# The LRU block's units in another order, wide square roots, and a later VectorE eviction

**Profiler page.** How to read it: one execution, slowest core, us unless ns; L and a number is a source line. 1 busy time by engine, 2 the same in 40 slices (tenths; PEclk the granted TensorE clock), 3 DMA queues, 4 the chain that set the end, 5 groups by cost and what they waited for, 6 DMA issues and landing times.

```text
span 2468.8 us, 53954 instructions; the slowest of 8 cores (2449.6 to 2468.8 us)
## 1 busy us (share of the span) xinstructions
PE 2118.0 (86%) x19237; PEld 1262.8 (51%) x19344; DVE 1115.5 (45%) x2408; ACT 1782.6 (72%) x2302; POOL 356.3 (14%) x270
## 2 busy tenths in 40 slices
PE   4758877968787888877999999999999999999697
PEld 0545452625344454535665556556565665666343
DVE  1464757566666677674224223242523333132321
ACT  1344756665757577665999989999999999999211
POOL 0211313122120313130200100000000000000143
PEclk8789998989899999988999999999999999999899
DMA  8654433434242526224602002020201002002285
GB/s 268 142 186 102 122 67 93 86 83 95 77 108 62 121 65 133 72 79 171 156 6 100 21 6 100 4 83 6 83 4 63 26 4 83 6 8 57 64 230 171
DMA packets 180025, 210.73 MB, mean 85 GB/s; under 512 B 77234, under 2 KB 138930, under 8 KB 176564
## 3 DMA queue, kind: packets, MB, share of 16 engines
q1 hardware_dynamic: 129508, 164.24, 21.3%
q0 software_dynamic: 50256, 43.03, 9.5%
HBM read 165.13 MB, written 62.05 MB: 92 GB/s over the span
## 4 chain that ended last, share of the span: by engine, by line
PE 48%; ACT 20%; DVE 15%; issue 11%; DMA 4%; DVEq 1%; POOL 1%; ACTq 0%; SPq 0%; POOLq 0%
PE psum L1466 17%; ACT arena L988 12%; PE psum L1447 10%; PE psum L1281 7%; PE psum L1513 6%; PE psum L1341 3%; DVE arena L1143 2%; ACT arena L971 2%; PE psum L1389 2%; ACT arena L979 1%; ACT arena L964 1%; DVE arena L1166 1%; DMA arena<-w_ada 1%; DMA g_d<-arena 1%; PE psum L1288 1%
## 5 line engine op out<-in xcount | busy, mean ns | idle before, releaser
L988 ACT ACTIVATE arena<-psum 128x1024 bf16<-128x1024 f32 (+1 forms) x1184 | 1088.8, 1065 | 51.5 <-PE psum L1447 49.7
L1466 PE MATMUL psum<-arena 128*128 128x129 bf16 x9344 | 726.9, 222 | 3.4 <-DVE arena L1191 3.4
L1466 PEld LDWEIGHTS psum<-arena 128*128 128x128 bf16 x9344 | 533.4, 98 | 255.1 <-issue 253.1
L1447 PE MATMUL psum<-arena 64*128 64x512 bf16 (+1 forms) x2368 | 462.6, 381 | 39.2 <-ACT arena L988 32.5
L1281 PE MATMUL psum<-arena 128*128 128x512 bf16 x1731 | 424.3, 393 | 41.5 <-ACT arena L931 12.1
L1281 PEld LDWEIGHTS psum<-arena 128*128 128x128 bf16 x1792 | 176.6, 101 | 261.4 <-issue 84.4
L1191 DVE COPY arena<-psum 128x387 f32<-128x387 f32 (+1 forms) x120 | 54.4, 509 | 527.7 <-PE psum L1466 527.7
L1341 PEld LDWEIGHTS psum<-arena 128*128 128x128 bf16 x3840 | 238.7, 102 | 35.4 <-issue 19.3
L1341 PE MATMUL psum<-arena 128*128 128x128 bf16 x3840 | 247.0, 227 | 10.9 <-ACT arena L919 4.2
L1447 PEld LDWEIGHTS psum<-arena 64*128 64x128 bf16 x2368 | 136.1, 93 | 191.7 <-issue 78.1
L815 POOL TENSOR_TENSOR arena<-arena 128x512 bf16<-128x512 f32 x96 | 135.5, 1413 | 422.9 <-DVE arena L1089 381.7
(11 more groups left out here) (131 smaller groups left out, 1946.7 us busy)
## 6 DMA issues: line engine op xcount, KB each, us to landing
arena<-xs SPq DMA_DIRECT2D x48, 512.0 KB, 6.1
arena<-rope_cos SPq DMA_DIRECT2D x64, 256.0 KB, 3.1
arena<-rope_ssin SPq DMA_DIRECT2D x64, 256.0 KB, 3.8
arena<-w_ada POOLq DMA_DIRECT2D x12, 1024.0 KB, 9.7
v_d<-arena SPq DMA_DIRECT2D x80, 130.0 KB, 2.6
kT_d<-arena SPq DMA_DIRECT2D x80, 128.0 KB, 3.0
g_d<-arena SPq DMA_DIRECT2D x40, 256.0 KB, 2.7
mix_d<-arena SPq DMA_DIRECT2D x80, 128.0 KB, 1.9
```

What stands on the lines that cost most here:

```text
L988: e.activation(out=Et[n % NE][:, :, 0:nq], in_=psum[:, 2 * ss_:2 * ss_ + 2, 0:nq], func=AF.Exp, scale=0.125).then_inc(e_ok, 1)
L1447: ins = e.matmul(bank(2 * ss_ + m)[:, 0:nq], lhsT=k_tile(n)[m * 64:(m + 1) * 64, :], rhs=q_cols(n)[m * 64:(m + 1) * 64, :], start=True, st ...
L1466: ins = e.matmul(region(r), lhsT=Et[n % NE][:, m, qs * 128:(qs + 1) * 128], rhs=v_tile(n), start=opens(n, r), stop=kt == nkt - 1, skip_gro ...
```

**Old kernel.**

- median of three runs: 2475.11 us
- the profiled execution: 2470.3 us
- its span, slowest core: 2468.8 us
- TensorE busy: 2118.0 us (86%)
- ScalarE busy: 1782.6 us (72%)
- VectorE busy: 1115.5 us (45%)
- GpSimd busy: 356.3 us (14%)

**Task.**

```python
u = centred_conv(x_lru, conv_w, conv_b)
r = sigmoid(u @ w_r + b_r); i = sigmoid(u @ w_i + b_i)      # per 128-wide block, per direction
log_a = -8 * r * softplus(-lam)
a = exp(log_a)
b = sqrt(-expm1(2 * log_a)) * (i * u)
h_t = a_t * h_{t-1} + b_t                                    # forward; and the same backward
lru = (h_forward + h_backward) * silu(g_lru)
out = concatenate([att, lru]) @ w_out
```

**Patch.** The order of a block is rewritten. The last silu gates (s2, s3) and the stores L0 to L3 of a block (written with a minus sign) are placed among the first chunks of the next block, and behind everything for the last block. The x units of the next block, which stood behind R1, are spread from c5 to R1. The square roots of a batch, one instruction for each set of 512 elements before, become one instruction for each contiguous run in the ring of 8 root slots (up to 4096 elements), and the semaphore is raised by the number of sets at its end. VectorE's part of c is placed 2 units late in its order and not 1.

```diff
 BLOCK = """
-c8 . . g8 c7 . i8 g7 c6 . . i7 g6 c5 . . i6 g5 c4 . . i5 g4 c3 . s8 i4 . R0 . W7 c2 . W6 g3 . . W8 H8 i3 g2 . W5 c1
-L8 . i2 . W4 g1 . . i1 c0 . . g0 . i0 . x8 R1 x7 . x6 W3 s0 x5 . W2 x4 s1 W1 . x3 W0 F x2 . H0 H1 H2 H3 x1 . L0 s2 x0
-L1 s3 . L2 . L3
+c8 . . g8 -L0 . c7 . -L1 i8 g7 -s2 c6 -L2 . i7 g6 -s3 c5 x8 . i6 g5 -L3 x7 c4 . i5 g4 x6 c3 . i4 . R0 . W7 . s8 c2 W6
+g3 . x5 . i3 . W8 H8 g2 . x4 c1 W5 L8 . i2 . g1 W4 x3 . c0 i1 . x2 g0 . x1 . i0 . R1 . x0 . W3 s0 . W2 s1 . W1 . W0 F
+. H0 H1 H2 H3 .
 """.split()
@@ order_to_attention
         for name in BLOCK if j < 7 else last:
-            if name == ".":
+            if name[0] == "-":
+
+                if j > 0:
+                    out.append((name[1], j - 1, int(name[2:] or 0)))
+            elif name == ".":
...
+    out += [(name[1], 7, int(name[2:] or 0)) for name in BLOCK if name[0] == "-"]
@@ act_prog
                 elif part == "R":
                     e.wait_ge(a_ok, N_SET * j + BATCH[a][-1] + 1)
-                    for k in BATCH[a]:
-                        M_ = root_slot(j, *SETS[k])
-                        e.activation(out=M_, in_=M_, func=AF.Sqrt, scale=-1.0, bias=1.0).then_inc(m_ok, 1)
+
+                    m0, m1 = N_SET * j + BATCH[a][0], N_SET * j + BATCH[a][-1] + 1
+                    while m0 < m1:
+                        n = min(8 - m0 % 8, m1 - m0)
+                        M_ = Mr[:, m0 % 8:m0 % 8 + n, :].rearrange("p a b -> p (a b)")
+                        e.activation(out=M_, in_=M_, func=AF.Sqrt, scale=-1.0, bias=1.0).then_inc(m_ok, n)
+                        m0 += n
@@ dve_prog
-                                     ("V", "V", 0), ("G", "G", 1), ("s", "s", 1), ("c", "c", 1), ("i", "i", 0), ("W", "W", 0),
+                                     ("V", "V", 0), ("G", "G", 1), ("s", "s", 1), ("c", "c", 2), ("i", "i", 0), ("W", "W", 0),
```

**Predicted.** No engine was taken as full in the LRU stage; TensorE waits in turn for ScalarE and VectorE. 7 and 2 less 3 make 6 us a block, 42 over seven, less 15: 27 gained, 2475 to 2448 us, between 2408 and 2492.

**Effect.** New time over old: 0.989, so faster.

The changed kernel takes 2444.8 us (median of four runs, 2442.8 to 2446.9), the one before 2472.2 us in the same session; the ratio is 0.989 with a 95% interval of 0.987 to 0.991, about 28 us or 1.1% faster.

The account below looks back on a forecast made before the run.

Parts of the forecast that it names:

- ScalarE's wait for the stored product, 7 us a block: At the block's end in the LRU stage: the new order removes this wait, 49.4 us over seven blocks, 7 us each.
- The x units leave the stretch of W3 to F ... I take 3 us off: Beside the forward scans, where VectorE is the limit: without x units TensorE has less to do, 3 us a block lost.
- VectorE's copy one unit later, 2 us a block: VectorE's convolution copy: placing it later removes part of 75.9 us of waits, up to 11 us a block, 2 counted.
- The wide roots save nothing: Square roots on ScalarE: eight took 4.27 us, first product held back 2 to 3 us; no gain and no loss counted.
- The last block loses 15 us: Last block, roots to attention: head units now stand ahead of R1, the tail of stores follows F unfilled; 15 us lost.
- The strongest way to the other side: Beside the scans: four banks fill, TensorE stands 10 us more a block at lower clock; 2525 us; over 2% slower: 0.11.

**Why the prediction was right in the sum and wrong in its terms.**

Forecast were 27 us gained, 2448 us; measured were 28 us, 2444.8 us. The total was right by luck, because errors of opposite sign met. The forecast had 42 us gained over seven blocks and 15 us lost in the last. In the traces the time from the first forward scan (F) to the last fell by 32 us. The time from the last block's second batch of square roots (R1) to the attention was 30.4 us for 32.1 us, no loss at all. The stretch ahead of the first F, which the forecast left out, took some 6 us more.

**The main cause of the measured gain** is that the block's last silu gates (s2, s3) and stores (L0 to L3), its tail, left the end of their block, together with units of TensorE's work leaving the stretch behind it. That stretch runs from F to the first batch of roots of the next block (R0). With the tail alone moved the kernel took 2458.7 us, 13 less than before. With all the rest of the change but not the tail it took 2486.9 us, 15 more than before. With both, 2444.8 us: the tail is worth 42 us in the new placement and 13 us in the old one. The stretch from F to R0 has two limits close together. One is ScalarE, which waited for the stored product L (49.4 us in seven blocks before). The other is TensorE, busy 285 of 341 us. To take away the wait alone met the second limit (334 us); to take away the TensorE work alone left the first (343 us); both together gave 300 us.

Two things about this stay open. TensorE was never busy all the time: in the six kernels without that wait the seven stretches were 45 to 57 us longer than its busy time, and no run shows what fills these us. And in the kernel with the tail put back VectorE stood 19.2 us for transfers of earlier products, where it had stood 4.4 us before, so the 42 us are not the price of ScalarE's wait alone.

**"ScalarE's wait for the stored product, 7 us a block"** was priced at its full length. The wait did vanish (49.4 to 1.7 us with the tail alone moved), but the time fell by 13 us, 1.8 us a block. The step that failed is the reading of an engine's wait as time on the path, in a stretch where TensorE was busy 84% of the time.

**"The x units leave the stretch of W3 to F ... I take 3 us off"** had the right mechanism at three times its size (R1, the second batch of roots, to F grew by 1 us a block), and missed the gain on the other side. In that stretch TensorE's work fell from 130 to 108 us over seven blocks, while VectorE's rose from 101 to 117 us: more head units, which need VectorE, took the places of the x units. In the block read closely (26.0 us in both kernels) VectorE stood 7.7 us before and 5.8 us after, the longest time right behind the roots (5.1 and 3.5 us) and never over 1.9 us at once from there to F: it sets the length. What was not counted is where the x units went: from R0 to R1 TensorE's work rose from 236 to 282 us and the length from 327 to 328.5 us. With the x and head units and the silu gate of the context chunk (s8) put back the kernel took 2461.4 us, 17 us more than the changed one. The stretch from R0 to R1 is the one of the gates: of 44.3 us in one block before, TensorE was busy 29.7 us and ScalarE 33.7 us, and with 10 us more of TensorE's work it took 45.2 us.

**"VectorE's copy one unit later, 2 us a block"** was mis-sized by half: with the copy one unit late again the changed kernel took 7.6 us more, 1.1 us a block, for 34 us of wait.

**"The wide roots save nothing"** was wrong by 7.8 us: with one instruction for each set again the changed kernel took 2452.6 us. The forecast took 0.53 us per set as a price that does not change with width. One instruction of 4096 elements takes 3.62 us and eight of 512 take 4.27 us. The first product did start later, 6.2 us after R1 in the last block (1096.1 to 1089.9) where it was 0.8 us (1125.2 to 1124.4); VectorE stood there until 1095.5 us for the eviction of a head unit. But before, VectorE had then stood 3.2 us for the silu gate behind the same roots, and the scan F came 17.9 us after R1 before and 18.4 us now. Over the whole kernel VectorE's waits for the roots came to 10.0 us with the wide form and to 6.3 us without it.

**"The last block loses 15 us"** named a real price, too large and in the wrong place. TensorE did stand 21.6 us ahead of the attention and not 3.2 us, but from R1 to the attention nothing was lost (30.4 us for 32.1). The head units taken from this stretch lengthened the blocks ahead instead. With the last block in its former order the kernel took 2435.5 us, 9 us less. R1 to the attention took 5.6 us more than in the changed kernel, but the whole from the first F to the attention 9 us less (mean of cores 0, 2 and 6).

**The strongest way to the other side** had TensorE standing 10 us more a block beside the scans. It stood 29 us more in seven blocks (46 us of 154, and 17 of 147 before), at a granted clock of 0.92 of full speed and not 0.98: 4 us a block, and paid for elsewhere. A kernel slower than the one before did come, by 15 us, when the moved tail alone was left out, but from the place of the tail and not from the scans.

**What to carry to other kernels.**

Where a stage is cut by marks of its own (here the roots and the scan), take length and busy time of the busiest engine for each stretch, before pricing a wait: here a wait of 49 us of another engine was worth 13 us, as the next limit stood close behind it, and that limit lay 45 to 57 us above TensorE's busy time. Two changes that each seem small can open the stretch together, so try a reordering as a whole and in its halves. Work of the filling engine belongs where the length is set by others, and some of it is better kept for the end, where nothing else fills the last chain: that was worth 9 us here, gained in the blocks ahead.

**What the runs showed of the hardware.**

- Square roots of 512, 1024 and 4096 elements a partition took 0.613, 1.040 and 3.617 us; eight of 512 back to back took 4.27 us, so they came 0.52 us apart. The Trainium skill, "ScalarE: Activation LUTs", section "What ACT_TABLE_LOAD costs", states 186 ns and 0.833 ns an element for an instruction with immediate scale and bias, and an overlap of some 93 ns back to back. By that, an estimate, 4096 elements take 3.60 us; the trace agrees.
- A scan of 512 elements on VectorE took 1.28 us, and the product of two tiles of the same size 0.68 us. The Trainium skill, "DVE: opcode table, instruction layouts, handler registers and perf-mode slots", section "6. Datapath and trigger behaviour", states that the built-in scan runs at half throughput; the trace agrees. The four scans of 512 are 5.1 us of each stretch from R1 to F, and F itself, 4.46 us for 2048 elements, opens the next one.
- While TensorE stood ahead of the attention the granted clock was 0.50 of full speed (1.2 GHz), and 0.58 in the mean of the attention's first 10 us. Before, with TensorE at work up to 3.2 us ahead of it, the first 10 us of the attention had 0.54 (1156.5 to 1166.5 us): the longer pause did not make the start of the attention dearer. The last 20 us ahead of the attention in the changed kernel, the 10 us from its first matmul on, and the next 20 us:

```profile
1100.00:1120.00 20.00, 0.00 (x0) 0.00 (x0) 17.49 (x17) 1.20 (x2) 5.82 (x4) 0.50 0.05 15
1120.00:1130.00 10.00, 8.24 (x55) 4.04 (x56) 0.66 (x1) 7.76 (x9) 0.00 (x0) 0.58 1.02 385
1130.00:1150.00 20.00, 19.88 (x231) 12.83 (x229) 0.00 (x0) 19.56 (x23) 4.93 (x5) 1.00 0.79 247
```
